# Narrowest attention group reads its halo beside the own tokens; weights of the gates' stage asked for one unit sooner

**Trace summary.** The page is one execution under the profiler, slowest core; times in us unless marked ns, Lnnn a source line. Parts: engine busy times, 40 slices in busy tenths (PEclk is TensorE's granted clock), DMA queues, the critical chain, the costliest instruction groups (busy, mean ns, idle before and its releaser), DMA issues.

```text
span 1528.7 us, 25997 instructions; the slowest of 8 cores (1516.0 to 1528.7 us)
## 1 busy us (share of the span) xinstructions
PE 1392.5 (91%) x9128; PEld 725.1 (47%) x9128; DVE 664.7 (43%) x968; ACT 555.2 (36%) x1048; POOL 281.3 (18%) x382
## 2 busy tenths in 40 slices
PE   3658799999999999999959999979999999999997
PEld 1323344456575565565524444434444444444443
DVE  3426474415647647647744444466111133211122
ACT  3433232225757757757542212153111222111111
POOL 2321110003514605514000000032110111000000
PEclk9779799999999999999969999999999999999999
DMA  7366432221412422401392310350984311444111
GB/s 193 115 120 173 127 98 79 80 41 31 92 43 54 90 53 59 115 21 58 99 230 41 71 28 14 91 158 7 159 152 69 70 55 56 79 73 82 29 56 56
DMA packets 47486, 126.72 MB, mean 83 GB/s; under 512 B 4856, under 2 KB 22264, under 8 KB 46976
## 3 DMA queue, kind: packets, MB, share of 16 engines
q0 software_dynamic: 12384, 51.91, 20.5%
q1 hardware_dynamic: 34976, 73.15, 14.3%
HBM read 154.32 MB, written 22.63 MB: 116 GB/s over the span
## 4 chain that ended last, share of the span: by engine, by line
PE 70%; issue 3%; DMA 2%; ACT 2%; DVE 2%; POOL 0%; DVEq 0%; SPq 0%; ACTq 0%; POOLq 0%
PE ps L318 55%; PE ps L1496 10%; DMA sT<-sn_d 2%; PE ps L975 2%; PE ps L953 2%; DVE tmp L1144 1%; ACT P L1045 1%; PE ps L1402 0%; ACT lnd L1063 0%; DVE t L1361 0%; DVE xs L1394 0%; DVE acc L1111 0%; ACT junk L1346 0%; ACT rb L1068 0%; ACT qT L1015 0%
## 5 line engine op out<-in xcount | busy, mean ns | idle before, releaser
L318 PE MATMUL ps<-h2T,wf 128*128 128x512 bf16 x1408 | 304.2, 379 | 1.9 <-ACT h2T L1409 1.9
L318 PEld LDWEIGHTS ps<-h2T,wf 128*128 128x128 bf16 x1408 | 137.7, 98 | 167.9 <-issue 2.0
L318 PE MATMUL ps<-hT_own,wq 128*128 128x512 bf16 x768 | 183.9, 388 | 6.2 <-PEq L264 3.0
L1535 DVE TENSOR_TENSOR aT<-sgf,ps 128x512 bf16<-128x512 f32 x88 | 60.5, 688 | 236.3 <-PE ps L318 236.3
L1496 PE MATMUL ps<-wf,aT 128*128 128x512 bf16 x704 | 153.4, 379 | 0.0
L1144 DVE SCALAR_TENSOR_TENSOR tmp<-ps,bias 128x256 f32<-128x256 f32 (+3 forms) x296 | 135.1, 498 | 39.7 <-PE ps L953 29.9
L318 PE MATMUL ps<-hT_own,wglu 128*128 128x512 bf16 (+1 forms) x640 | 131.9, 364 | 15.8 <-DMA wglu<-w_glu 6.4
L1509 ACT ACTIVATE sgf<-ps 128x512 f32<-128x512 f32 x88 | 52.5, 597 | 246.6 <-PE ps L318 246.6
L1045 ACT ACTIVATE P<-tmp 128x256 bf16<-128x256 f32 (+2 forms) x256 | 107.6, 465 | 83.8 <-DVE tmp L1144 80.5
L318 PE MATMUL ps<-hT_own,wgt 128*128 128x512 bf16 x512 | 117.0, 382 | 0.0
L318 PEld LDWEIGHTS ps<-hT_own,wq 128*128 128x128 bf16 x768 | 70.4, 99 | 94.1 <-issue 20.4
(11 more groups left out here) (116 smaller groups left out, 1615.5 us busy)
## 6 DMA issues: line engine op xcount, KB each, us to landing
wf<-w_f POOLq DMA_DIRECT2D x55, 512.0 KB, 5.5
wq<-w_qkv POOLq DMA_DIRECT2D x12, 768.0 KB, 8.9
xin<-x_own SPq DMA_DIRECT2D x16, 512.0 KB, 5.9
xin<-x_halo SPq DMA_DIRECT2D x16, 512.0 KB, 8.3
x<-x_own SPq DMA_DIRECT2D x16, 512.0 KB, 21.7
y<-x SPq DMA_DIRECT2D x16, 512.0 KB, 2.7
bias<-bias SPq DMA_DIRECT2D x12, 512.0 KB, 8.2
u_d<-uT SPq DMA_DIRECT2D x8, 520.0 KB, 3.1
```

The costliest lines, as they stand in the source:

```text
L318: ins = e.matmul(out, l, r, start=(start and i == 0), stop=(stop and i == len(pairs) - 1))
L1535: e.tensor_tensor(out=self.aT[:, j, qq * 512:(qq + 1) * 512], in0=self.sgf[n % 2][:, :], in1=self.bank[self.p6_pair(n) + 1][:, :], op=ALU. ...
```

**Timings so far.**

| | us |
|---|---|
| time, median of 3 | 1529.83 (1528.4 to 1532.31) |
| profiled execution | 1530.26, span 1528.7 on the slowest core (core 5) |
| spans of the 8 cores | 1516.0 to 1528.7 |
| TensorE busy | 1392.5 (91% of the span) |
| wait of TensorE for `sT`, by core 0, 1, 3, 5, 7 | 11.0, 8.8, 11.1, 12.5, 11.4 |

**Reference program.**

```python
DILATED_GROUPS = ((128, 1), (512, 4), (2048, 16))     # window, dilation; 8 heads of 64 each
h = rms_norm(x, g_pre_mix[l])
z = h @ w_in[l]
q, k, v, glu_in, z_ga, z_gc = jnp.split(z, ...)
y_attn = dilated_attention_mixer(q, k, v, rel_bias_table, w_attn_out[l])   # merged o @ w_attn_out
y_conv = conformer_conv_mixer(glu_in, ...)            # silu(layer_norm(conv(glu))) @ w_conv_out + b
merged = jax.nn.sigmoid(z_ga) * y_attn + jax.nn.sigmoid(z_gc) * y_conv
x = x + rms_norm(merged @ w_mix_out[l], g_post_mix[l])
h = rms_norm(x, g_pre_ffn[l])
x = x + rms_norm(swiglu_ffn(h, w_ffn_in[l], w_ffn_out[l]), g_post_ffn[l])
```

**Patch.** Units of dilation 1 no longer read `hT_halo`: their halo keys and values come from the first 128 columns of `hT_own`, which hold the same tokens. With that, the last reader of `hT_halo` is the projection of unit 10 (dilation 4), and GpSimd issues the loads of `wgt`, `wao` and `wco` at the end of its work for unit 9, once those projections are done, instead of at the end of unit 10 after the projections of unit 11. The load of `sT` is left where it was.

```diff
@@ p2_gpsimd
-            if u == NU - 2:
-                e.wait_ge(*tk.at("pj", STEP0[NU] - 1))
+            if u == NU - 3:
+
+                e.wait_ge(*tk.at("pj", STEP0[NU - 1] - 1))
                 e.dma_start(out=self.wgt[0][:, :, :], in_=self.w_gate[0]).then_inc(*tk.dma("wgt", 0, 0))
                 e.dma_start(out=self.wao[:, :, :], in_=self.w_ao).then_inc(*tk.dma("wao", 0))
                 e.dma_start(out=self.wco[:, :, :], in_=self.w_co).then_inc(*tk.dma("wco", 0))
@@ p2_proj
         elif kind == "kh":
             ins = self.mm(e, bank[:, 0:n], [(w[:, 1, kc * 128:(kc + 1) * 128],
+                                             self.hT_own[:, kc, 0:n] if dl == 1 else
                                              self.hT_halo[:, kc, h0 + a:h0 + a + n]) for kc in range(KC)])
         else:
             for q in range(n):
                 c, j = divmod(a + q, nb + 1)
                 pairs = []
                 for kc in range(KC):
-                    if j == 0:
+                    if j == 0 and dl > 1:
                         a0 = h0 + c
                         lhs = self.hT_halo[:, kc, a0:a0 + 127 * dl + 1:dl]
                     else:
```

**Predicted.** Transfers were taken to bound the start of the gates' stage; 12.5 us of wait plus 2.2 us of clock made 14.7 us on core 5, about 13 to 14.5 on the slowest core, hence 1516 us, range 1511.5 to 1521.

**Outcome.** The edit saved 0.86% of the run time.

| | before | after |
|---|---|---|
| time, us, median | 1529.44 (4 runs) | 1517.1 (4 runs, 1515.26 to 1518.63) |
| ratio, 95% interval | | 0.9914 (0.9902 to 0.9927) |
| profiled execution, slowest core | 1528.7 (core 5) | 1516.4 (core 3) |
| wait of TensorE for `sT`, 8 cores | 7.6 to 12.5 | none |

The ratio puts the gain at 11.2 to 15.0 us. In some executions the cores of one half of the chip ran at a lower clock and the time was about 2 to 11% longer; such executions are left out of the times and ratios here. The first view after the change is the timeline of core 5, the core of the earlier trace rows: start, us, engine, line, operation, and in brackets the idle time before and what ended it (none here).

A forecast was written before the change was run, and what follows sets the result against it.

The forecast's parts named there:

- The weights are nearly through when `sT` starts, and `sT` lands in about 12 us, at the latest near 783 us: Start of the gates' stage: weights asked for about 31 us sooner leave `sT` the engines, landing before TensorE waits at 784.7.
- 12.5 us of wait and 2.2 us of clock come back: Core 5, gates' stage: the 12.5 us wait for `sT` goes, and most of 2.2 us lost to TensorE's lower clock returns.
- The slowest core gains about 13 to 14.5 us; behind this TensorE stays busy: Whole kernel: other cores waited 8.8 to 11.4 us but are shorter; no later wait takes back the 13 to 14.5 us.
- the sum: Core 5: 12.5 us of wait for `sT` plus 2.2 us of lower clock, 14.7 us in all.
- The halo's address costs nothing: Units of dilation 1: reading the halo at its other address changes no matmul's size and costs nothing.
- The way to the other side, a collision with the transfers of unit 10: Early weights hold up unit 10's bias, `oT` and layer-norm transfers, `sT` stays slow: about 1532 us; chance of slower 0.02.

**Why the prediction was right.**

Predicted were 1516 us (1511.5 to 1521) and faster; measured 1517.1 us, ratio 0.9914 (0.9902 to 0.9927).

**The main cause.** At the start of the gates' stage TensorE waited 7.6 to 12.5 us for the convolution's output `sT`, because its 4 MB were on the DMA engines together with 4 MB of weights asked for two microseconds earlier: a piece of it took 34.7 us to land (median of four) on the slowest core, and 15.0 us on the same core once the weights were asked for 31 us sooner. The wait is gone on every core. With the halo's address changed and the loads left at their place the kernel took 1529.99 us (ratio 1.0002) and the wait was whole; with all weights early and a copy of the same weights put beside `sT` it took 1549.16 us; with half of the weights left late `sT` landed in 18.9 to 22.6 us, nothing waited, and it took 1516.3 us. What sharing meant is in the queues' packets: from 770 to 780 us the kernel before moved 88 packets of the weights, 1.43 MB, and 94 of SyncE's queue, 0.39 MB, in which `sT` was; after the change SyncE's queue moved 3.49 MB in that stretch.

**"The weights are nearly through when `sT` starts, and `sT` lands in about 12 us, at the latest near 783 us."** Right in what hangs on it, wrong in the 12 us. On core 5 the weights were through at 757.5 us, half a microsecond before `sT` was asked for, and its last piece landed at 779.0 us, ahead of the first matmul on it at 784.1. But from the first ask to the last landing it took 21.0 us and not 12. The term left out is the reload of `oT`: the early weights held up the layer norm's last store (25.2 us instead of 1.7), the reload waits for that store, and so its 1.6 MB went out directly ahead of `sT` and landed at 764.9 us. That used up part of the slack, of which 5.1 us were left on core 5 and up to 10.6 on the others. With half of the weights left late 0.1 to 4.7 us were left, so half of the change was enough, but not by much.

**"12.5 us of wait and 2.2 us of clock come back."** Right on the core for which it was summed. On core 5 the stretch from the first gate matmul to the first on `sT` became 12.5 us shorter and the stretch from there to the last matmul on `sT` 2.2 us, from 187.6 to 185.4 us. After the wait TensorE had run at a granted clock of 0.50, the 1.2 GHz level, for its first matmuls on `sT` (eight in 3.57 us); without it they ran at 1.00, the 2.4 GHz level (eight in 1.89 us). The Trainium skill, "TensorE: Matmul & The Clock Gate", Part 1, has the engine's clock fall to half when it has stood idle and come back with work; the trace agrees, 0.50 against 1.00 in the window from 790 to 800 us.

**"The slowest core gains about 13 to 14.5 us; behind this TensorE stays busy."** Slightly too large as a median, 12.3 us, though inside the interval of the ratio (11.2 to 15.0 us). The slowest core changed. Core 3 gained 11.6 us before `sT` and 1.9 us in the gates' stage. It gave back 2.0 us ahead of the change's place, a difference between two executions, 0.9 us between there and the gates, where the early weights meet the transfers of unit 10, and 1.6 us behind the gates' stage. That last term the sum put at nothing: "TensorE stays busy" leaves out the pauses there (before the change TensorE stood 11.6 us in 7 waits for VectorE's `xs` on core 5), in which the clock can fall to 0.50. Each fall went with 1.6 to 1.7 us: before and after the change the stretch from the last matmul on `sT` to the end took 542.3 us on the cores with none, 544.0 with one and 545.4 to 545.6 with two. Two falls came on 8 of the 16 cores in the two kernels in which TensorE does not wait for `sT` (this one and the one with half of the weights left late), and on none of the 32 cores in the four in which it does. So the change seems to cost about 1.6 us there on some cores; why the clock falls a second time was not tried. The forecast of 1516 us stood for a gain of 13.8 us. The 1.5 us that were missing are about the size of this term, but executions differ by as much, so that it is the whole reason is not shown.

**"The halo's address costs nothing."** Right: 1.0002 (0.9990 to 1.0013) with it alone.

**The way to the other side, a collision with the transfers of unit 10.** It happened and cost little. The bias load went from 5.1 to 24.4 us, the store of `oT` from 3.5 to 12.3 us, and the last store of the layer norm from 1.7 to 25.2 us, which moved the reload of `oT` by 23 us. From the issue of `oT`'s store to the first gate matmul core 5 took 51.2 us before and 51.1 after; on two of the eight cores, core 3 among them, it became 0.9 us more. On the others those transfers had more slack than the collision took.

**How the shared engines were read.** The DMA share alone hides the cause: it was about 1 in the window from 760 to 780 us before and after. The GB/s seem to show it, 199 and 181 with the weights in the stretch against 304 and 349 without, but they count what is written, and the weights are read as f32 and written as bf16: counted as read, the 1.43 MB of weights and 0.39 MB of `sT`'s queue from 770 to 780 us are 3.25 MB, or 325 GB/s. What tells the cause is the share of each queue, 84.7% for the weights' and 14.6% for `sT`'s. The Trainium skill, "DMA: Bandwidth & Descriptors", section "SWDGE vs HWDGE vs iDMA", says that GpSimd's and SyncE's queues feed different inner queues of the same DMA engines, which take turns. The trace agrees, 88 packets of one against 94 of the other in that window, but the packets were 16 KB and 4 KB, so that taking turns gave `sT` a fifth of the bytes: its first piece landed at 785.0 us, just behind `wco` at 784.8.

**What to carry to other kernels.**

When an engine stands for a transfer, look at what else is on the DMA engines between ask and landing, not only at when the transfer was asked for: here the load that was waited for kept its place, and moving another out of its way gave the whole gain. Read the packets and the share of each queue there, not the GB/s of all. Moving a part may be enough: with all weights moved `sT` had 5.1 us or more to spare, and with half of the bytes moved it was still in time and the kernel as fast. Look at the slack of what the moved transfers meet in their new place, and at what waits for them: a bias load that took five times as long cost nothing to be seen on six of eight cores, but a small store that went from 1.7 to 25.2 us pushed another load in front of the one that was to be freed.

**What the runs showed of the hardware that I had not expected.**

The page of the kernel before, DMA queues: packets, MB, share of 16 engines over the span; and the bytes read from HBM and written to it.

```profile
q0 software_dynamic: 12384, 51.91, 20.5%
q1 hardware_dynamic: 34976, 73.15, 14.3%
HBM read 154.32 MB, written 22.63 MB: 116 GB/s over the span
```

- Loads with a cast on GpSimd's queue took about twice the DMA engines' time for a MB written: 20.5% of the span for 51.91 MB is 6.0 us a MB, and the plain transfers of SyncE's queue, 14.3% for 73.15 MB, 3.0 us a MB. These loads read two bytes for each that they write, from f32 to bf16 (2 x 51.91 + 73.15 - 22.63 are the 154.3 MB read), so for a MB read the price is the same; whether the cast itself costs anything is not shown. The sum of 4.2 MB of each, 38 us, is near the 34.7 to 37.8 us in which the median and the last piece of `sT` landed, and 2.1 MB at 6 with 4.2 MB at 3 make 25 us, against 18.2 to 25.6 us for its pieces on the slowest core with `wco` alone, half of the weights, left at its old place.
- Copies inside HBM on GpSimd's queue, beside the load of `sT`, were dearer than these prices: 5.3 us a MB without a cast, and with the cast 59.2% of the engines between 757 and 815 us for 4.19 MB, 8.2 us a MB.
- The same pauses of TensorE lowered the clock not at all, once or twice on different cores of one program, and each fall to 0.50 went with 1.6 to 1.7 us of a stretch of about 544 us. A second fall was seen on 8 of 16 cores without the wait for `sT` and on none of 32 with it. What decides it was not tried.
